# Silu, gating, turns and copies of the gated rows in two column halves, in a mixture-of-experts encoder layer

### What does this kernel compute?

```python
def hierarchical_moe(h, w_group, b_group, w_router, b_router, w_gate, w_up, w_down):
    ...
    y = jnp.zeros((T, D), jnp.float32)
    for g in range(N_GROUPS):
        for e in range(EXPERTS_PER_GROUP):
            hid = jax.nn.silu(xt @ w_gate[g, e]) * (xt @ w_up[g, e])
            y = y + ((gate[:, g, e:e + 1].astype(hid.dtype) * hid) @ w_down[g, e]).astype(jnp.float32)
    return y.astype(h.dtype).reshape(B, S, D)
```

### What was edited?

In each visit silu and the gating product run as two instructions each, over columns 4i, 4i+1 (first half) and 4i+2, 4i+3 (second half) of the 512, each with a semaphore increment of its own. TensorE turns the first two blocks once the first halves are there, into bank 4, and signals; it turns the other two into columns 256 to 511 of bank 7. VectorE copies each half by itself. The down product starts after the first copy and waits for the second before its third of four steps.

```diff
--- before.py
+++ after.py
@@ -214,6 +214,8 @@
 
         xg = lambda s: R2[:, 2048 + 1024 * s:3072 + 1024 * s].rearrange("p (b f) -> p b f", b=2)
         silu = lnB[:, :].rearrange("p (b f) -> p b f", b=2)
+        by_part = lambda ap, c: ap.rearrange("p (s h c) -> p h s c", h=2, c=2)[:, c, :, :]
+        turned_hid = lambda c: PS[:, 7 if c else 4, 256 * c:256 * c + 256]
         yrow = lambda u: R2[:, 1024 * u:1024 + 1024 * u]
         xgT = lambda u: Q[:, 1024 * u:1024 + 1024 * u].rearrange("p (k s) -> p k s", k=KC)
         pair_xgT = Q[:, 0:2048].rearrange("p (u k s) -> p k u s", u=2, k=KC)
@@ -815,7 +817,9 @@
 
                     def silu_of(s):
                         act.wait_ge(gu_done[s], p * 2 + (u + 1))
-                        nc.scalar.activation(silu[HALF:P, s, :], PS[0:HALF, s, :], ACT.Silu).then_inc(silu_ok[s], 1)
+                        for c in range(2):
+                            nc.scalar.activation(by_part(silu[HALF:P, s, :], c), by_part(PS[0:HALF, s, :], c),
+                                                 ACT.Silu).then_inc(silu_ok[s], 1)
 
                     def y_left(s):
                         act.wait_ge(down_done[s], p * 2 + (u + 1))
@@ -826,7 +830,7 @@
                     with act.If(n > HALF):
                         silu_of(1)
                     with act.Else():
-                        act.sem_inc(silu_ok[1], 1)
+                        act.sem_inc(silu_ok[1], 2)
                     rows_of(0, u, p * 2 + (u + 3))
                     with act.If(peak > HALF):
                         rows_of(1, u, p * 2 + (u + 3))
@@ -1268,9 +1272,10 @@
                     rank_rows(u, col_of(p, u + 2))
 
                     def gated(s):
-                        dve.wait_ge(silu_ok[s], p * 2 + (u + 1))
-                        tt(hid[HALF * s:HALF * s + HALF, :], silu[HALF:P, s, :], PS[HALF:P, s, :],
-                           ALU.mult).then_inc(hid_ok[s], 1)
+                        for c in range(2):
+                            dve.wait_ge(silu_ok[s], p * 4 + (2 * u + c + 1))
+                            tt(by_part(hid[HALF * s:HALF * s + HALF, :], c), by_part(silu[HALF:P, s, :], c),
+                               by_part(PS[HALF:P, s, :], c), ALU.mult).then_inc(hid_ok[s], 1)
 
                     def y_right(s):
                         dve.wait_ge(down_done[s], p * 2 + (u + 1))
@@ -1281,9 +1286,11 @@
                     with dve.If(n > HALF):
                         gated(1)
                     with dve.Else():
-                        dve.sem_inc(hid_ok[1], 1)
-                    dve.wait_ge(ht_done, p * 2 + (u + 1))
-                    nc.vector.tensor_copy(hidT(u), PS[:, 4, :].rearrange("p (c s) -> p c s", c=FC)).then_inc(hidt_ok, 1)
+                        dve.sem_inc(hid_ok[1], 2)
+                    for c in range(2):
+                        dve.wait_ge(ht_done, p * 4 + (2 * u + c + 1))
+                        nc.vector.tensor_copy(hidT(u)[:, 2 * c:2 * c + 2, :],
+                                              turned_hid(c).rearrange("p (c s) -> p c s", c=2)).then_inc(hidt_ok, 1)
                     dve.wait_ge(idxmm_done, p * 2 + (u + 2))
                     tokens_of_slots(1 - u, loop_link)
                     assert seen[0] == per_visit
@@ -1720,6 +1727,8 @@
 
                         slots = slice(HALF * s, HALF * s + HALF)
                         for k in range(FC):
+                            if k == 2 and s == 0:
+                                pe.wait_ge(hidt_ok, p * 4 + (2 * u + 2))
                             nc.tensor.matmul(PS[0:HALF, 5 + s, :], hidT(u)[:, k, slots], down_w(u)[:, k, 0:512],
                                              start=(k == 0), stop=(k == FC - 1))
                             last = nc.tensor.matmul(PS[HALF:P, 5 + s, :], hidT(u)[:, k, slots], down_w(u)[:, k, 512:1024],
@@ -1750,15 +1759,17 @@
                     pe.wait_ge(idx_ok, p * 2 + (u + 1))
                     pe.wait_ge(ranked_ok, p * 2 + (u + 2))
                     slot_tokens(1 - u)
-                    pe.wait_ge(hid_ok[0], p * 2 + (u + 1))
-                    pe.wait_ge(hid_ok[1], p * 2 + (u + 1))
                     for c in range(FC):
-                        last = nc.tensor.transpose(PS[:, 4, P * c:P * c + P], hid[:, c::FC], ident[:, :])
-                    last.then_inc(ht_done, 1)
+                        if c % 2 == 0:
+                            pe.wait_ge(hid_ok[0], p * 4 + (2 * u + c // 2 + 1))
+                            pe.wait_ge(hid_ok[1], p * 4 + (2 * u + c // 2 + 1))
+                        last = nc.tensor.transpose(turned_hid(c // 2)[:, P * (c % 2):P * (c % 2) + P], hid[:, c::FC], ident[:, :])
+                        if c % 2:
+                            last.then_inc(ht_done, 1)
                     if u:
                         turn_pair_rows(p * 2 + 4, peak)
                     pe.wait_ge(down_in[u], p * 16 + 16)
-                    pe.wait_ge(hidt_ok, p * 2 + (u + 1))
+                    pe.wait_ge(hidt_ok, p * 4 + (2 * u + 1))
                     for s in range(2):
                         if u or not first_pair(p):
                             pe.wait_ge(ya_ok[s], p * 2 + u)
```

### Where does the old version spend its time?

One profiled execution on the slowest core, in us unless ns is written; L12 is line 12 of the kernel. 1 busy time (PEld: TensorE's weight loads), 2 busy tenths in 40 slices (PEclk: granted clock), 3 DMA queues, 4 the chain that ended last, 5 costly groups with the idle time before them and its releaser, 6 DMA issues.

```text
span 1055.3 us, 14944 instructions
## 1 busy us (share of the span) xinstructions
PE 941.5 (89%) x5054; PEld 590.4 (56%) x5055; DVE 435.5 (41%) x1034; ACT 271.2 (26%) x525; POOL 127.7 (12%) x112
## 2 busy tenths in 40 slices
PE   6979999989999989985999999999999999999930
PEld 6768887557788966874444444444444443443310
DVE  3963223666457343365323223333333223232336
ACT  4433113775441334012111111111111111111111
POOL 0600000300033002150002000000000000000005
PEclk9989999999999999976999999999999999999975
DMA  9553223021222222452299769999999999999843
GB/s 351 214 125 137 81 80 135 16 76 36 81 81 80 80 80 47 160 211 108 89 388 420 276 234 382 424 424 426 421 424 426 425 422 424 425 424 423 359 149 132
DMA packets 50122, 255.83 MB, mean 242 GB/s; under 512 B 7776, under 2 KB 9824, under 8 KB 29600
## 3 DMA queue, kind: packets, MB, share of 16 engines
q1 hardware_dynamic: 44256, 248.60, 58.9%
q0 software_dynamic: 2752, 4.20, 1.1%
q10 hardware_dynamic: 3072, 2.46, 0.9%
HBM read 248.89 MB, written 11.34 MB: 247 GB/s over the span
## 4 chain that ended last, share of the span: by engine, by line
PE 66%; DMA 16%; DVE 7%; issue 3%; ACT 3%; POOL 3%; SPq 0%; ACTq 0%; POOLq 0%; DVEq 0%
PE PS L1713 18%; DMA units<-in_w_up 15%; PE PS L1351 7%; PE PS L1353 7%; PE PS L1352 7%; PE PS L1723 7%; PE PS L1651 5%; PE PS L1458 2%; PE PS L1474 2%; DVE w_lo L917 2%; PE PS L1664 1%; PE PS L1573 1%; DVE H L904 1%; PE PS L1619 1%; PE PS L1341 1%
## 5 line engine op out<-in xcount | busy, mean ns | idle before, releaser
L1713 PE MATMUL PS<-units,Q 128*64 128x512 f32 x544 | 239.0, 593 | 12.2 <-issue 8.3
L1715 PE MATMUL PS<-units,Q 128*64 128x512 f32 x560 | 246.4, 594 | 0.0
L1713 PEld LDWEIGHTS PS<-units,Q 128*64 128x64 f32 x544 | 73.2, 137 | 162.4 <-issue 162.4
L1723 PE MATMUL PS<-units,Q 128*64 128x512 f32 x280 | 126.5, 596 | 13.3 <-issue 12.4
L1725 PE MATMUL PS<-units,Q 128*64 128x512 f32 x280 | 127.0, 598 | 0.0
L536 POOL DMA_INDIRECT y_dram<-R,sidx x32 | 34.3, 1072 | 505.2 <-DVE sidx L1262 277.1
L1272 DVE TENSOR_TENSOR Q<-lnB,PS 64x512 f32<-64x512 f32 x35 | 24.1, 690 | 167.4 <-ACT lnB L818 167.3
L818 ACT ACTIVATE lnB<-PS 64x512 f32<-64x512 f32 x35 | 20.6, 590 | 231.6 <-PE PS L1715 231.6
L1723 PEld LDWEIGHTS PS<-units,Q 128*64 128x64 f32 x280 | 35.7, 136 | 76.2 <-issue 74.3
L1715 PEld LDWEIGHTS PS<-units,Q 128*64 128x64 f32 x560 | 75.5, 137 | 0.0
L1351 PE MATMUL PS<-aT_hi,w_hi 128*128 128x512 f32 (+1 forms) x200 | 71.5, 357 | 0.0
(11 more groups left out here) (217 smaller groups left out, 1619.1 us busy)
## 6 DMA issues: line engine op xcount, KB each, us to landing
units<-in_w_up SPq DMA_DIRECT2D x32, 2048.0 KB, 19.7
units<-in_w_down SPq DMA_DIRECT2D x32, 2048.0 KB, 17.7
units<-in_w_gate SPq DMA_DIRECT2D x31, 2048.0 KB, 15.1
units<-in_w_in SPq DMA_DIRECT2D x4, 2048.0 KB, 9.0
units<-in_xkv SPq DMA_DIRECT2D x3, 2048.0 KB, 13.9
units<-in_w_out SPq DMA_DIRECT2D x2, 2048.0 KB, 7.6
units<-in_xq SPq DMA_DIRECT2D x2, 2048.0 KB, 8.3
units<-in_xo SPq DMA_DIRECT2D x2, 2048.0 KB, 8.4
```

The source lines that it names most:

```text
L1713: nc.tensor.matmul(PS[0:HALF, s, :], xgT(u)[:, k, slots], gate[:, k, :], start=(k == 0), stop=(k == KC - 1))
L1715: last = nc.tensor.matmul(PS[HALF:P, s, :], xgT(u)[:, k, slots], up_w(u)[:, k, :], start=(k == 0), stop=(k == KC - 1))
L1723: nc.tensor.matmul(PS[0:HALF, 5 + s, :], hidT(u)[:, k, slots], down_w(u)[:, k, 0:512], start=(k == 0), stop=(k == FC - 1))
```

### How fast was the old version?

| | |
|---|---|
| time, median of 3 runs | 1057.52 us (1057.43 to 1058.15) |
| the profiled execution | 1057.01 us, span 1055.3 us |
| granted TensorE clock, mean | 0.964 |
| TensorE busy | 941.5 us (89%) |
| VectorE busy | 435.5 us (41%) |
| ScalarE busy | 271.2 us (26%) |
| weight queue q1 | 248.60 MB, 58.9% of 16 engines' span |
| chain that ended last | PE 66%, DMA 16%, DVE 7% |

### Faster or slower?

New time over old: 0.9983, so close to no change.

| | before | after |
|---|---|---|
| time, median of 20 runs each | 1057.51 us (1055.36 to 1059.66) | 1056.15 us (1054.31 to 1057.71) |
| span of the profiled execution | 1055.3 us | 1053.5 us |
| ratio after / before | | 0.9983, 95% interval 0.9976 to 0.9990 |

The change makes the kernel 0.17% faster, 1.8 us, with an interval from 0.10% to 0.24% (1.1 to 2.5 us). The 1.8 us are the difference of the means, 1057.8 and 1056.1 us; the medians in the table differ by 1.4 us.

What follows compares the result with a forecast made beforehand. TensorE was taken to set the expert stage's pace before about 650 us, the weight stream after. 4 x 0.56 = 2.2 us less 0.3 us gave 1.9 us gained: 1055.6 us, range 1054.6 to 1057.3 us.

Steps and rivals of the forecast that it cites:

- Silu and gating are off the path: Expert visits: gating ends at 516.44 us, TensorE comes to the turns at 517.10 us, so halving them gains nothing.
- The gain per even visit: Down product's wait for the copy: first copy about 0.29 us earlier and 0.42 instead of 0.69 us long, 0.56 us gained.
- The waits added to TensorE's queue: Added waits in TensorE's queue in seven or eight visits cost 0.3 us, taken off the gain.
- The odd visits hide the copy: In odd visits the turns of the next pair's rows (1.24 us) cover the copy; only even visits wait.
- The stream eats what is won later: From 650 us to near 1000 us the weight stream binds the stage; TensorE's gains there go to waits for weights.
- The sum: Four even visits ahead of 650 us at 0.56 us give 2.2 us, less 0.3 us for added waits: 1.9 us.

### Why was the prediction right, step by step?

The main cause, outright: the change shortens the wait of the down product for the copy of the turned rows by 0.50 us in every even visit, and only the four even visits that lie ahead of about 650 us, the time from which the weight loads run without rest, bring that to the end. With the halves in the first four pairs of visits alone the kernel took 1055.96 us, ratio 0.9982 to the kernel before; with the halves in the other twelve pairs alone it took 1057.99 us, ratio 0.9996 with an interval that holds 1. Those two intervals overlap (0.9970 to 0.9994 and 0.9984 to 1.0008), but the traces part them: the stage ended 1.66 us earlier with the early halves and 0.05 us later with the late ones. The whole change has 0.9983 (0.9976 to 0.9990), 1.8 us.

Point by point:

- **Silu and gating are off the path: right.** The prediction read that hid, the gated rows, was ready about 0.66 us before TensorE came to turn them, and gave silu and gating in halves no gain. With only silu and gating in halves the kernel took 1057.66 us (ratio 0.9996, interval 0.9986 to 1.0005), and the gate load at the border (the one near 650 us) was issued at the same 134.12 us from the first up load of the stage as before. With them whole and the rest in halves the kernel took 1055.85 us, ratio 0.9982: the whole gain.
- **The gain per even visit: mechanism right, size a little large.** Forecast 0.56 us: first copy 0.29 us earlier and 0.27 us shorter. Measured 0.50 us: from the start of the turns to the down product 1.60 us before and 1.10 us after. The first copy came 0.23 us earlier, not 0.29 us, and a half copy took 419 ns against 692 ns, the 0.27 us forecast. So the mis-sized part is the start: the forecast took half of 0.59 us for two turns, and two turns fewer brought the copy forward by 0.06 us less.
- **The waits added to TensorE's queue: this step missed.** The prediction took off 0.3 us for them in seven or eight visits. The three odd visits that lie wholly ahead of the border have the added waits and nothing to gain. From gate load to gate load they lasted 14.57, 17.71 and 27.99 us before and 14.58, 17.71 and 28.02 us after: 0.04 us more in all, at most 0.03 us in one.
- **The odd visits hide the copy: right.** The same numbers show it: no gain there. In these visits the turns of the next pair's rows stand between those of hid and the down product.
- **The stream eats what is won later: right for the end, too simple for the visits.** The prediction had the stage bound by the weight stream from 650 us on. In fact the first wait of TensorE ahead of a gate and up product came only at 799 us in the kernel before. The even visits until then kept their gain, 13.62 instead of 14.13 us, but these waits then set in earlier, at 753 us instead of 799 us, and took it back. From 650 us on the waits ahead of the down product fell from 10.0 to 3.9 us and those ahead of the gate and up products rose from 10.6 to 15.9 us. With half of the down weights left out of the loads, so that TensorE sets the pace in the whole stage, the kernel took 1044.57 us without the change and 1034.95 us with it, and the stage became 8.14 us shorter, 16 visits of 0.51 us. With the full stream the end of the stage came 2.25 us earlier, of which 2.03 us were there at the gate load near 650 us; the other 0.2 us are no more than what the end of the stage differs by between kernels that are alike in turns and copies (0.2 to 0.3 us). The halves of the first four pairs alone gave 2.13 us at that gate load and 1.66 us at the end; why 0.5 us were lost on the way is not shown.
- **The sum.** 4 x 0.56 less 0.3 gave 1.9 us. In the traces the four even visits ahead of the border, from load to load, became 0.52, 0.51, 0.53 and 0.51 us shorter, 2.07 us, and the three odd ones 0.04 us longer: 2.03 us. The forecast had 0.17 us too much in the even visits and 0.26 us too much taken off, and that these two nearly cancelled is luck. The forecast median of 1055.6 us lies 0.5 us under the 1056.15 us measured; the medians differ by 1.4 us and the means by 1.8 us, against the 1.9 us forecast.

The loads run at 424 GB/s wherever this kernel's stream sets the pace, with a DMA share of 1.01. The Trainium skill, page "DMA: Bandwidth & Descriptors", section "Where 436 GB/s comes from", puts the ceiling of the ports between the DMA engines and SBUF at 435 GB/s. The trace is within 3% of it. The same section has loads from HBM bound at some 358 GB/s for each core; this trace, of one core, does not agree, and the 424 GB/s measured decide. With no rest left in the stream, an earlier issue wins nothing there: halves in the last twelve pairs alone left the end of the stage where it was (501.62 against 501.57 us from the first up load).

A half copy costs more than half: 419 ns for 256 columns against 692 ns for 512. By the slope between the two, an estimate from these two means, 146 ns of each do not go with the width. The Trainium skill, page "VectorE: DVE Perf Modes", section "The TRN2 errata", speaks, for operands in SBUF, of a fixed cost per instruction, measured as about 150 cycles (an estimate of 156 ns at its 0.96 GHz), and advises pieces of 512 elements or more. The 146 ns here, of copies out of PSUM, are near that cost, and VectorE's busy time, with gating in halves too, did rise, from 435.5 to 440.2 us. The advice would have cost time here: the half copies paid, since TensorE waited for the first of them.

Left open: behind 650 us the waits ahead of the down product fell by 6.1 us and those ahead of the gate and up products rose by 5.3 us, a difference of 0.8 us, while the end of the stage gained only 0.2 us more there. Ends of matmuls are modelled in the trace, which may be the reason; no run shows it.

### What carries over to other kernels?

When a change shortens a wait in a loop that runs first at the pace of an engine and then at the pace of its loads, count only the passes of the loop up to the last rest of the DMA stream, and not up to the first wait for a load. Here the first was at 650 us and the second at 799 us; the passes that counted were 4 of 16, and 2.0 of 8.1 us. A copy between two products can be cut in two so that the second product starts on the first half; what that wins is the head start of the first piece plus the shorter copy. Where the producer is hidden already, as silu and gating were by 0.66 us, cutting it as well wins nothing.

### What was not expected of the hardware?

- Waits of TensorE on semaphores that are already met cost next to nothing here: three more of them in each visit made three odd visits of 14.57, 17.71 and 27.99 us longer by 0.01, 0.00 and 0.03 us.
- Gating on pieces of two columns at a stride of four cost VectorE no more than columns in one piece: 422 ns for 256 such columns, against 419 ns for a copy of 256 columns in one piece (690 and 692 ns for 512).
- The time up to the expert stage differs by up to 4.4 us between executions of kernels that are the same up to there (first up load issued at 514.08 to 518.46 us), more than twice the gain, while the early visits repeat to 0.2 us from there: the 7th gate load comes 134.12 us later in three traces of kernels with whole copies up to there, and 134.31 us in a fourth.
